# First stage of a hybrid encoder layer: memory layout of its loads, their order, and K blocks among the V tiles

## The chip, the cores and the metric

The kernel runs on all 8 cores of one Trainium2 chip. The metric is the device time in microseconds of the slowest core. The cores exchange nothing: each has its own 2048 tokens and a halo of 512 on both sides (the batch has two sequences of 8192 tokens, four cores each).

## What is computed

One encoder layer: a combined input projection, neighbourhood attention (group A, 8 heads of 64), a bidirectional gated recurrence (group B, 4 heads of 128), an output projection and a LayerNorm. The change touches only the first stage of group A and the loads of inputs.

```python
def hybrid_layer(x, layer, w_in, b_in, rpb, ...):
    h = jnp.einsum('btd,de->bte', x, w_in) + b_in            # 1024 -> 4608
    q_a, k_a, v_a, g_a, q_h, z_fwd, z_bwd, i_h, g_h = jnp.split(h, split_at, axis=-1)
    o_a = neighbourhood_attention(heads_a(q_a), heads_a(k_a), heads_a(v_a), rpb)
    o_a = o_a * jax.nn.silu(g_a)
    ...                                                      # o_h: HGRN2, two directions
    y = jnp.einsum('bte,ed->btd', jnp.concatenate([o_a, o_h], axis=-1), w_out) + b_out
    r = (DEEPNORM_ALPHA * x + y).astype(jnp.float32)
    ...                                                      # LayerNorm
```

Attention: the tokens are a grid 64 wide. A query sees a window of 8 rows by 16 columns. Queries are taken in blocks of 16 columns (j = 0 to 3), each with 32 columns of keys.

## The kernel before, in words

**Data.** Inputs lie in device memory in f32 and are turned into bf16 by the load itself, which is why they are issued from GpSimd (the POOL queue). XT holds x transposed: six groups of 512 tokens, each 128 partitions x 8 slices k of the 1024 channels x 512 tokens. Groups 1 to 4 are the core's own tokens, groups 0 and 5 its halo. W[0] to W[4] hold 512 columns of a weight as 128 x 8 x 512. In memory xT is [1024, 3072] and w_in [1024, 4608], so a partition's part of a load is eight separate pieces of 2 KB (1 KB for half a group).

**Order of the loads** (GpSimd, one queue): half of group 0 (xg0h), the V weights in two halves (wv), groups 1 to 4, half of group 5 (xg5l), then K, Q and gate weights (wk, wq, wg), whole. SyncE issues the loads without a conversion: constants, the V bias BVA, and the tables of the attention bias (STG, f32, 896 KB each, one buffer; ScalarE turns each into an exp table T16, line 534, and only then may the next one come).

**First stage.** ScalarE gathers columns of XT into XS (line 546, two V tiles per kt, three buffers). TensorE runs 20 V tiles (block8, line 229: 8 matmuls of 128 x 512), waiting on s_axs for XS. VectorE adds the bias into VX (line 769). Then follow K blocks 0 to 4 of head pair 0 (kblk, lines 241 to 253; block 0 covers the two half groups with 16 short matmuls, line 247), copied out by kevac (line 782), then the first Q block. All these blocks and the gate blocks take turns in a ring of two PSUM banks, PR[0] and PR[1]: a block waits until the one two before it has been copied out. VX holds V for j = 0 and 3; for j = 1 and 2 it is shifted by partitions with small copies inside the on-chip memory: 16 DMAs for each j (lines 1198 and 1199), in two halves that wait for 10 and 20 finished V tiles (s_vva), all issued from SyncE. They signal vx1 and vx2.

**Attention.** 16 units u: head pair u // 4, column block JO[u % 4] = 0, 3, 1, 2. A unit runs on TensorE: one or two K blocks of the next head pair, scores 1, the next Q block, values 0, scores 2, the next gate block, values 1, scores 0 of the next unit, values 2. ScalarE: exp of the scores (line 577), qevac (line 555), egate (line 562), and in three units of four a new table (line 534, two halves). Unit 2 first uses vx1, unit 3 first uses vx2. At the start of unit 1 (once values of unit 0 are done, s_pv) GpSimd loads the other halves of groups 0 and 5 (xg0l, xg5h), at unit 2 the weights wi into W[0]. Both are used only by group B, after unit 15.

**After that.** Group B, output projection and LayerNorm, whose loads wait for events of the computation and not for a fixed time.

Of the kernel before, what the change touches and what calls it, by code (L numbers as in the profile page):

```python
# [14 lines left out]
DM = 1024  # L15
# [45 lines left out]
def build_nc():  # L61
    nc = bass.Bass("TRN2", target_bir_lowering=False)
    d_xT = nc.dram_tensor("xT", [DM, NTOK], F32, kind="ExternalInput").ap()
    d_xN = nc.dram_tensor("xN", [NLOC, DM], F32, kind="ExternalInput").ap()
    d_win = nc.dram_tensor("w_in", [DM, 4608], F32, kind="ExternalInput").ap()
    d_wout = nc.dram_tensor("w_out", [DM, DM], F32, kind="ExternalInput").ap()
    d_bout = nc.dram_tensor("bout", [1, DM], F32, kind="ExternalInput").ap()
# [125 lines left out]
    with ExitStack() as es:  # L193
# [11 lines left out]

        kbank, qbank, gbank = [(20 + i) % 2 for i in range(5)], [25 % 2], [26 % 2]
        at = 27
        for u in range(15):
# [3 lines left out]
            gbank.append((at - 1) % 2)  # L212

        @block.tensor
        def _(e):
# [15 lines left out]

            e.wait_ge(S["wv"], 32)
            for t in range(20):
                e.wait_ge(S["axs"], t + 1)
                b = ring()
                block8(PR[b][:, :], lambda k: XS[t // 2 % 3][:, k, t % 2, :], lambda k: W[0][:, k, :], S["av"])
                rel[b] = ((S["vva"], t + 1),)
            nk = [0]

            def kblk(hp, i):
                b = ring()
                w = lambda k: W[1][:, k, hp * 128:(hp + 1) * 128]
# [494 lines left out]
        def _(e):  # L738
# [9 lines left out]
            for d in range(2):  # L748
# [15 lines left out]
                            op1=ALU.add).then_inc(S["der"], 1)  # L764
            e.wait_ge(S["bva"], 16)
            for t in range(20):
                e.wait_ge(S["av"], t + 1)
                c = (t // 2 * 4 + 3 * (t % 2)) * 512
                e.tensor_tensor(out=VX[:, c:c + 512], in0=PR[t % 2][:, :], in1=BVA[:, :], op=ALU.add).then_inc(S["vva"], 1)  # L769

            nk = [0]
# [319 lines left out]
        def _(e):  # L1091
            def loadw(slot, src, c0, sig, k0=0, k1=8):
                e.dma_start(out=W[slot][:, k0:k1, :], in_=src[:, k0:k1, c0:c0 + 512]).then_inc(S[sig], 16)  # L1093

            def loadx(g, c0, c1, sig):
                e.dma_start(out=XT[:, g, :, c0:c1], in_=xTv[:, :, g * 512 + c0:g * 512 + c1]).then_inc(S[sig], 16)
# [57 lines left out]
            for n in range(0, 45):  # L1154
# [26 lines left out]
        def _(e):  # L1181
            e.dma_start(out=CST[:, :], in_=d_cst[:, :]).then_inc(S["cst"], 16)
            e.dma_start(out=BVA[:, :], in_=d_bva[:, :]).then_inc(S["bva"], 16)

# [4 lines left out]

            VXv = VX[:, 0:40 * 512].rearrange("p (kt j c) -> p kt j c", j=4, c=512)  # L1190
            for half in range(2):
                e.wait_ge(S["vva"], 10 * (half + 1))
                ks = slice(5 * half, 5 * half + 5)
                for j, sig in ((1, "vx1"), (2, "vx2")):
                    n0 = 32 - KC0[j]
                    for r in range(4):
                        p = 32 * r
                        e.dma_start(out=VXv[p:p + n0, ks, j, :], in_=VXv[p + KC0[j]:p + 32, ks, 0, :]).then_inc(S[sig], 16)
                        e.dma_start(out=VXv[p + n0:p + 32, ks, j, :], in_=VXv[p:p + KC0[j], ks, 3, :]).then_inc(S[sig], 16)
            e.dma_start(out=BVH[:, :], in_=d_bvh[:, :]).then_inc(S["bvh"], 16)  # L1200
# [75 lines left out]
def _prep_inputs(x, w_in, b_in, rpb, lb_fwd_logits, lb_bwd_logits, hg_norm_gain, w_out, b_out, ln_gain, ln_bias):  # L1276
# [22 lines left out]
    for c in range(NCORES):  # L1299
# [25 lines left out]
```

## Time and profile before

| | us |
|---|---|
| median of 3 runs | 624.93 (622.11 to 625.84) |
| profiled execution, device time | 621.99 |
| its slowest core's span (core 2) | 620.4 |
| fastest core's span (core 1) | 615.0 |
| TensorE busy, core 2 | 497.7 (80%) |
| VectorE busy | 443.1 (71%) |
| ScalarE busy | 399.3 (64%) |

Times in the rows count from the start of the core's span. Sizes and GB/s of a load with a conversion count the bytes that land (bf16); twice as many are read from memory.

### The profile page before, as it was taken

How to read it: one execution, taken by the hardware profiler on the slowest of the kernel's cores; microseconds unless marked ns; L12 is line 12 of the kernel's file. 1: busy time of each engine (PE TensorE's matmuls, PEld its weight loads, DVE VectorE, ACT ScalarE, POOL GpSimd, SP SyncE). 2: the span in 40 equal slices, each digit the busy share in tenths (PEclk: the TensorE clock that was granted, in tenths of full speed). 3: DMA queues.
4: the chain of work that ended last, by engine and by line, in shares of the span. 5: the costliest groups of instructions: out<-in, count | busy, mean ns of one | idle time of the engine just before them, and what ended most of it. 6: DMA issues, size and time to landing. Idle time of an engine off the chain costs nothing.

```text
span 620.4 us, 11785 instructions; the slowest of 8 cores (615.0 to 620.4 us)
## 1 busy us (share of the span) xinstructions
PE 497.7 (80%) x3440; PEld 239.4 (39%) x3488; DVE 443.1 (71%) x821; ACT 399.3 (64%) x662; POOL 140.9 (23%) x124
## 2 busy tenths in 40 slices
PE   0889698999999777899999985567788998887890
PEld 0334254544544433344444442233333333333330
DVE  1233557788988856688788885467878988989674
ACT  2244157486777846678887786458868878885542
POOL 6000010000000110002211122020113546547576
PEclk9999989899999979999999997679799999999995
DMA  9999959231135680000000006400030221222334
GB/s 131 156 186 167 219 149 176 79 110 70 62 119 112 93 129 2 1 2 2 2 1 2 1 2 131 72 2 2 0 138 2 102 102 69 102 103 69 135 107 165
DMA packets 29805, 50.79 MB, mean 82 GB/s; under 512 B 1456, under 2 KB 23600, under 8 KB 29616
## 3 DMA queue, kind: packets, MB, share of 16 engines
q0 software_dynamic: 19808, 17.83, 21.0%
q1 hardware_dynamic: 9936, 32.22, 15.4%
q8 instruction: 30, 0.49, 0.3%
q14 instruction: 31, 0.25, 0.1%
HBM read 56.86 MB, written 8.39 MB: 105 GB/s over the span
## 4 chain that ended last, share of the span: by engine, by line
PE 39%; ACT 21%; issue 15%; DVE 13%; DMA 7%; POOL 2%; DVEq 1%; ACTq 1%; another core or an unknown queue 1%; POOLq 0%; SPq 0%
PE pr L229 15%; PE ps L229 10%; DMA xt<-xT 6%; PE pv L458 5%; ACT x L613 3%; ACT x L611 3%; ACT px L577 3%; ACT sig L615 3%; DVE y L893 2%; ACT x L617 2%; PE pv L448 1%; PE pv L304 1%; ACT ket L623 1%; DVE ke L920 1%; PE pr L247 1%
## 5 line engine op out<-in xcount | busy, mean ns | idle before, releaser
L229 PE MATMUL ps<-xt,w 128*128 128x512 bf16 x548 | 143.2, 404 | 2.1 <-issue 0.8
L229 PE MATMUL pr<-xt,w 128*128 128x512 bf16 x374 | 91.4, 390 | 6.0 <-DMA w<-w_in 4.2
L229 PEld LDWEIGHTS ps<-xt,w 128*128 128x128 bf16 x576 | 56.9, 103 | 64.0 <-issue 15.5
L1151 POOL TENSOR_TENSOR s<-yr,cm 128x384 bf16<-128x384 f32 x32 | 26.4, 826 | 195.7 <-DVE yr L967 195.7
L611 ACT ACTIVATE x<-ps,der 128x512 f32<-128x512 f32 x40 | 27.5, 687 | 66.3 <-PE ps L229 54.2
L229 PE MATMUL pr<-w,xs 128*128 128x512 bf16 x157 | 38.1, 401 | 22.2 <-DMA w<-w_in 17.3
L577 ACT ACTIVATE px<-ps 128x928 f32<-128x928 f32 (+1 forms) x48 | 46.0, 959 | 11.4 <-PE ps L279 11.3
L229 PEld LDWEIGHTS pr<-xt,w 128*128 128x128 bf16 x384 | 34.8, 100 | 47.1 <-issue 11.9
L229 PE MATMUL pr<-w,xt 128*128 128x512 bf16 x187 | 44.6, 380 | 1.6 <-DVE vh L881 1.1
L769 DVE TENSOR_TENSOR vx<-pr,bva 128x512 bf16<-128x512 f32 x20 | 13.8, 692 | 40.4 <-PE pr L229 40.4
L893 DVE TENSOR_TENSOR_SCAN y<-m,x 128x512 f32<-128x512 bf16 x20 | 24.5, 1225 | 24.3 <-ACT x L617 24.3
L1145 POOL TENSOR_SCALAR s<-yc,cm 128x128 bf16<-128x128 f32 x32 | 24.4, 763 | 63.3 <-ACT cm L637 63.3
L304 PE MATMUL pv<-p,vx 128*64 128x176 bf16 (+5 forms) x640 | 30.0, 232 | 10.1 <-DVE p L822 7.6
L546 ACT ACTIVATE xs<-xt 128x1024 bf16<-128x1024 bf16 x20 | 19.5, 1043 | 28.8 <-DMA xt<-xT 28.8
L1166 POOL TENSOR_TENSOR lnb<-lnb,lnp 128x1024 f32<-128x1024 f32 x15 | 35.4, 2358 | 6.9 <-ACT lnb L695 6.9
L895 DVE TENSOR_TENSOR_SCAN y<-x,m 128x512 f32<-128x512 f32 x20 | 24.7, 1236 | 16.4 <-ACT x L617 16.4
L1177 POOL TENSOR_TENSOR lnb<-lnb,lnp 128x1024 f32<-128x1024 f32 x15 | 35.6, 2372 | 2.2
L1093 POOL DMA_DIRECT2D w<-w_in x10 | 8.6, 877 | 118.8 <-PE pr L229 92.1
L617 ACT ACTIVATE x<-sig,der 128x512 f32<-128x512 f32 x40 | 32.6, 815 | 3.7
L458 PE MATMUL pv<-w,oa 128*128 128x512 bf16 x111 | 33.2, 382 | 0.1
L782 DVE TENSOR_SCALAR kx<-pr,cst 128x512 bf16<-128x512 f32 (+1 forms) x48 | 29.1, 656 | 5.7 <-PE pr L229 3.6
L304 PEld LDWEIGHTS pv<-p,vx 128*64 128x64 bf16 x640 | 23.1, 112 | 25.6 <-issue 25.2
(124 smaller groups left out, 1013.7 us busy)
## 6 DMA issues: line engine op xcount, KB each, us to landing
stg<-tab SPq DMA_DIRECT2D x12, 896.0 KB, 4.8
w<-w_in POOLq DMA_DIRECT2D x8, 1024.0 KB, 15.5
lnb<-xN SPq DMA_DIRECT2D x16, 512.0 KB, 3.3
out<-lnb SPq DMA_DIRECT2D x15, 512.0 KB, 2.6
xt<-xT POOLq DMA_DIRECT2D x4, 1024.0 KB, 30.0
xt<-xT POOLq DMA_DIRECT2D x4, 512.0 KB, 9.5
w<-w_out POOLq DMA_DIRECT2D x2, 1024.0 KB, 13.2
vx<-vx SPq DMA_DIRECT2D x16, 120.0 KB
```

Of the source, the lines that this page charges most:

```text
L229: ins = e.matmul(out, lhsT=lhs(k), rhs=rhs(k), start=(k == 0), stop=(k == 7))
L304: ins = e.matmul(PV[u % 2][64 * hh:64 * hh + 64, nd, q0:q0 + w], lhsT=lhs, rhs=P16[i][:, hh, c:c + w], start=(i == 0 and x == 0), stop=(i ...
L458: ins = e.matmul(out, lhsT=lhs, rhs=w[:, c, :], start=(c == 0), stop=(c == 7))
L577: e.activation(out=PX[x % 2][:, :, 0:w], in_=PS[:, :, 0:w], func=AF.Exp, scale=0.125).then_inc(S[("exa", "exb", "exc")[i]], 1)
L611: e.activation(out=x, in_=BZ, func=AF.Exp, scale=-1.0, bias=dc(D_NZ + 4 * d + h)).then_inc(S["ae"], 1)
L617: e.activation(out=x, in_=SIG[z % 2][:, :], func=AF.Ln, scale=dc(D_OML + 4 * d + h), bias=dc(D_LB + 4 * d + h)).then_inc(S["alf"], 1)
L782: ins = e.tensor_scalar(out=dst[:, 2 * aa:2 * aa + 2, r0 * 32:(r0 + nr) * 32].rearrange("p b (r c) -> p b r c", c=32), in0=bass.AP(PR[b], ...
L893: e.tensor_tensor_scan(out=y[:, :], data0=M64[:, :], data1=x[:, 1:513], initial=0.0, op0=ALU.mult, op1=ALU.add).then_inc(S["vsc"], 1)
L895: e.tensor_tensor_scan(out=y[:, :], data0=x[:, 0:512], data1=M64[:, :], initial=0.0, op0=ALU.add, op1=ALU.mult).then_inc(S["vsc"], 1)
L1151: e.tensor_tensor(out=S16[n % 2][:, m1 * 128:m1 * 128 + 384].rearrange("p (m c) -> p m c", m=3), in0=YR[:, :, :], in1=CM[n % 2][:, m1:m1 + ...
L1166: e.tensor_tensor(out=b[:, :], in0=b[:, :], in1=LNP[:, 0:DM], op=ALU.mult).then_inc(S["gga"], 1)
L1177: e.tensor_tensor(out=b[:, :], in0=b[:, :], in1=LNP[:, DM:2 * DM], op=ALU.add).then_inc(S["gbi"], 1)
```

## The change

It does five things. (1) The host lays x and all weights out so that what a partition gets in one load is one contiguous row (16 KB of f32 for a group or a weight, 8 KB for half a group). (2) K, Q and gate weights of group A are stored by head pair, and the columns of pair 0 are loaded apart (wk, wq, wg, a quarter each; K's right behind group 1), the other three quarters last (wkr, wqr, wgr). (3) K blocks 1 to 4 of head pair 0 run behind V tiles 5, 9, 13 and 17; block 0 stays behind V tile 19. (4) The shift copies for j = 2 go on GpSimd's queue, those for j = 1 stay on SyncE's. (5) xg0l and xg5h are loaded at unit 5 in place of unit 1, wi at unit 7 in place of unit 2; BVA waits for xg0h.

```diff
-    d_xT = nc.dram_tensor("xT", [DM, NTOK], F32, kind="ExternalInput").ap()
+    d_xG = nc.dram_tensor("xG", [4, 128, 8, 512], F32, kind="ExternalInput").ap()
+    d_xE = nc.dram_tensor("xE", [4, 128, 8, 256], F32, kind="ExternalInput").ap()
-    d_win = nc.dram_tensor("w_in", [DM, 4608], F32, kind="ExternalInput").ap()
+    d_win = nc.dram_tensor("w_in", [9, 128, 4096], F32, kind="ExternalInput").ap()
...
+    WF = [w[:, :, :].rearrange("p a b -> p (a b)") for w in W]
+    WP = [w.rearrange("p (q k c) -> p q k c", q=4, k=8) for w in WF]
...
+        def vshift(e, j, sig):
+            VXv = VX[:, 0:40 * 512].rearrange("p (kt j c) -> p kt j c", j=4, c=512)
+            n0 = 32 - KC0[j]
+            for half in range(2):
+                e.wait_ge(S["vva"], 10 * (half + 1))
+                ks = slice(5 * half, 5 * half + 5)
+                for r in range(4):
+                    p = 32 * r
+                    e.dma_start(out=VXv[p:p + n0, ks, j, :], in_=VXv[p + KC0[j]:p + 32, ks, 0, :]).then_inc(S[sig], 16)
+                    e.dma_start(out=VXv[p + n0:p + 32, ks, j, :], in_=VXv[p:p + KC0[j], ks, 3, :]).then_inc(S[sig], 16)
...
-            e.wait_ge(S["wk"], 16)
-            for i in range(5):
-                kblk(0, i)
+            e.wait_ge(S["wv"], 32)
+            for t in range(20):
+                vtile(t)
+                if t == 5:
+                    e.wait_ge(S["wk"], 16)
+                if t in (5, 9, 13, 17):
+                    kblk(0, (t - 1) // 4)
+            kblk(0, 0)
             e.wait_ge(S["wq"], 16)
             qblk(0)
...
+                if u == 0:
+                    e.wait_ge(S["wkr"], 16)
...
+                if u == 3:
+                    e.wait_ge(S["wqr"], 16)
...
+                if u == 3:
+                    e.wait_ge(S["wgr"], 16)
...
             loadx(0, 256, 512, "xg0h")
-            loadw(0, win, 1024, "wv", 0, 4)
-            loadw(0, win, 1024, "wv", 4, 8)
-            for g in range(1, 5):
+            loadw(0, d_win[2], "wv", 0, 2048)
+            loadw(0, d_win[2], "wv", 2048, 4096)
+            loadx(1, 0, 512, "xg1")
+            loadw(1, d_win[1], "wk", 0, 1024)
+            for g in range(2, 5):
                 loadx(g, 0, 512, f"xg{g}")
             loadx(5, 0, 256, "xg5l")
-            loadw(1, win, 512, "wk")
-            loadw(2, win, 0, "wq")
-            loadw(3, win, 1536, "wg")
+            loadw(2, d_win[0], "wq", 0, 1024)
+            loadw(3, d_win[3], "wg", 0, 1024)
+            loadw(1, d_win[1], "wkr", 1024, 4096)
+            loadw(2, d_win[0], "wqr", 1024, 4096)
+            loadw(3, d_win[3], "wgr", 1024, 4096)
             e.memset(VX[:, 40 * 512:], 1.0).then_inc(S["ipool"], 1)
+            vshift(e, 2, "vx2")
...
-                if u == 1:
-                    e.wait_ge(S["pv"], 3)
+                if u == 5:
+                    e.wait_ge(S["pv"], 15)
                     loadx(0, 0, 256, "xg0l")
                     loadx(5, 256, 512, "xg5h")
-                if u == 2:
-                    e.wait_ge(S["pv"], 6)
+                if u == 7:
+                    e.wait_ge(S["pv"], 21)
                     e.wait_ge(S["av"], 20)
-                    loadw(0, win, 3584, "wi")
+                    loadw(0, d_win[7], "wi")
...
+            e.wait_ge(S["xg0h"], 16)
             e.dma_start(out=BVA[:, :], in_=d_bva[:, :]).then_inc(S["bva"], 16)
```

How the change moves instructions, at the two places where it matters. TensorE, the end of the V tiles before: w_55 are the V weights, w_56 those of K, w_57 of Q; rows with an L247 are the K block of the two half groups.

```order
L229 MATMUL pr<-w_55,xs_83 128x512 x16
L229 MATMUL pr<-w_55,xs_81 128x512 x16
L247 MATMUL pr<-xt,w_56 128x256 x16
L229 MATMUL pr<-xt,w_56 128x512 x32
L229 MATMUL pr<-xt,w_57 128x512 x8
```

TensorE, the same place now (line 229 has become 243, line 247 has become 260):

```order
L243 MATMUL pr<-xt,w_56 128x512 x8
L243 MATMUL pr<-w_55,xs_82 128x512 x16
L243 MATMUL pr<-w_55,xs_83 128x512 x16
L243 MATMUL pr<-xt,w_56 128x512 x8
L243 MATMUL pr<-w_55,xs_81 128x512 x16
L260 MATMUL pr<-xt,w_56 128x256 x16
L243 MATMUL pr<-xt,w_57 128x512 x8
```

The four long K blocks (8 matmuls each) have left their place behind the last V tile, and each stands behind four V tiles; the number of matmuls is the same.

GpSimd's queue before, from the first load to the first one of the attention units (w_58 are the gate weights):

```order
L1096 DMA xt<-xT 128x8x256
L1093 DMA w_55<-w_in 128x4x512 x2
L1096 DMA xt<-xT 128x8x512 x4
L1096 DMA xt<-xT 128x8x256
L1093 DMA w_56<-w_in 128x8x512
L1093 DMA w_57<-w_in 128x8x512
L1093 DMA w_58<-w_in 128x8x512
L1107 MEMSET vx 128x64
L1096 DMA xt<-xT 128x8x256 x2
```

GpSimd's queue now, the same stretch up to the first shift copies:

```order
L1121 DMA xt<-xE 128x8x256
L1117 DMA w_55<-w_in 128x2048 x2
L1121 DMA xt<-xG 128x4096
L1117 DMA w_56<-w_in 128x1024
L1121 DMA xt<-xG 128x4096 x3
L1121 DMA xt<-xE 128x8x256
L1117 DMA w_57<-w_in 128x1024
L1117 DMA w_58<-w_in 128x1024
L1117 DMA w_56<-w_in 128x3072
L1117 DMA w_57<-w_in 128x3072
L1117 DMA w_58<-w_in 128x3072
L1136 MEMSET vx 128x64
```

Whole groups and weights have become single rows per partition; the half groups keep eight pieces in their destination. Behind these rows stand 16 shift copies (lines 226 and 227), which have left SyncE's queue.

## Rows read from the trace of the kernel before

**Rows 1.** The page: 40 slices of the span, 15.5 us each, core 2
```profile
DMA  9999959231135680000000006400030221222334
GB/s 131 156 186 167 219 149 176 79 110 70 62 119 112 93 129 2 1 2 2 2 1 2 1 2 131 72 2 2 0 138 2 102 102 69 102 103 69 135 107 165
```

**Rows 2.** Waits before 130 us, core 2: total us, times, longest
```profile
ACT xs L546 <- DMA xt<-xT: 28.8, 5, 11.2
PE pr L229 <- DMA w<-w_in: 21.6, 2, 17.3
...
ACT t L534 <- DMA stg<-tab: 1.7, 1, 1.7
```

**Rows 3.** Timeline of ACT, core 2: start us, us busy, what [idle before <-releaser]
```profile
10.10 2.00 ACT L546 ACTIVATE xs<-xt 128x1024 bf16<-128x1024 bf16 x2 [4.14 <-DMA xt<-xT]
23.26 3.89 ACT L546 ACTIVATE xs<-xt 128x1024 bf16<-128x1024 bf16 x4 [11.15 <-DMA xt<-xT]
30.85 3.89 ACT L546 ACTIVATE xs<-xt 128x1024 bf16<-128x1024 bf16 x4 [3.70 <-DMA xt<-xT]
40.37 3.89 ACT L546 ACTIVATE xs<-xt 128x1024 bf16<-128x1024 bf16 x4 [5.63 <-DMA xt<-xT]
48.47 5.78 ACT L546 ACTIVATE xs<-xt 128x1024 bf16<-128x1024 bf16 x6 [4.20 <-DMA xt<-xT]
...
104.52 0.95 ACT L534 ACTIVATE t<-stg 128x896 bf16<-128x896 f32 x1 [1.69 <-DMA stg<-tab]
```

**Rows 4.** Timeline of PE, core 2, same columns
```profile
17.31 6.55 PE L229 MATMUL pr<-w,xs 128*128 128x512 bf16 x16 [17.31 <-DMA w<-w_in]
...
49.77 10.52 PE L229 MATMUL pr<-w,xs 128*128 128x512 bf16 x47 [1.03 <-DVE vx L769]
60.13 1.91 PE L247 MATMUL pr<-xt,w 128*128 128x256 bf16 x16
...
67.51 3.61 PE L229 MATMUL pr<-xt,w 128*128 128x512 bf16 x16 [0.16 <-DVE kx L782]
72.16 0.38 PE L279 MATMUL ps<-qt,kx 64*128 64x176 bf16 x6 [1.04 <-ACT qt L555]
76.78 3.57 PE L229 MATMUL pr<-xt,w 128*128 128x512 bf16 x8 [4.24 <-DMA w<-w_in]
80.15 2.48 PE L247 MATMUL pr<-xt,w 128*128 128x256 bf16 x16
...
108.66 5.07 PE L229 MATMUL pr<-xt,w 128*128 128x512 bf16 x15 [0.18 <-issue]
...
119.93 1.92 PE L247 MATMUL pr<-xt,w 128*128 128x256 bf16 x16
...
156.06 1.92 PE L247 MATMUL pr<-xt,w 128*128 128x256 bf16 x16
```

**Rows 5.** DMA queue of the GpSimd loads, 10 to 30 us: packets, MB, share
```profile
q0 software_dynamic: 3157, 3.17, 115.6%
```

**Rows 6.** DMA in 40 slices of 430 to 480 us, and its queue
```profile
GB/s 0 7 0 0 0 0 0 0 0 0 0 0 0 0 0 0 0 52 383 416 413 406 33 7 0 0 0 0 0 0 0 0 0 13 0 0 0 0 0 0
...
q1 hardware_dynamic: 576, 2.10, 11.8%
```

**Rows 7.** The page, groups of instructions: busy us, mean ns of one, idle before
```profile
L782 DVE TENSOR_SCALAR kx<-pr,cst 128x512 bf16<-128x512 f32 (+1 forms) x48 | 29.1, 656 | 5.7 <-PE pr L229 3.6
```

**Rows 8.** Tile vx before 110 us: duration ns min/median/max, first and last start
```profile
L1198 SPq DMA_DIRECT2D vx<-vx x16: 685/742/988, 56.4 to 80.7; - x16
```

**Rows 9.** Timeline of POOL, core 2
```profile
89.89 1.75 POOL L1096 DMA_DIRECT2D xt<-xT  x2 [78.54 <-PE pv L304]
```

**Rows 10.** Timeline of PE, core 0
```profile
81.47 2.41 PE L247 MATMUL pr<-xt,w 128*128 128x256 bf16 x16
...
118.62 1.92 PE L247 MATMUL pr<-xt,w 128*128 128x256 bf16 x16
```

**Rows 11.** Span and clock of core 0
```profile
core 0: 620.1 us, clock 0.944
```

More of the change, by code:

```diff
@@ L183, in dc @@
         return DER[:, i:i + 1]
-    names = ("cst bva bvh bout lnp wv wk wq wg wi wqh wzf wzb wgh wo0 wo1 xg0h xg0l xg5l xg5h xg1 xg2 xg3 xg4 "
+    names = ("cst bva bvh bout lnp wv wk wq wg wkr wqr wgr wi wqh wzf wzb wgh wo0 wo1 xg0h xg0l xg5l xg5h xg1 xg2 xg3 xg4 "
              "tab vx1 vx2 xn0 xn1 xn2 xn3 so0 so1 so2 so3 "
@@ L202, in nk_of, with vbank @@
             return 0 if u // 4 == 3 else (2 if u % 4 == 3 else 1)
-        kbank, qbank, gbank = [(20 + i) % 2 for i in range(5)], [25 % 2], [26 % 2]
+        def vbank(t):
+            return (t + max(0, (t - 2) // 4)) % 2
+        kbank, qbank, gbank = [(6 + 5 * i) % 2 for i in range(4)] + [24 % 2], [25 % 2], [26 % 2]
         at = 27
@@ L230, in block8, with vtile @@
                 ins.then_inc(sig, 1)
-            e.wait_ge(S["wv"], 32)
-            for t in range(20):
+            def vtile(t):
                 e.wait_ge(S["axs"], t + 1)
@@ L242, in kblk @@
                 b = ring()
-                w = lambda k: W[1][:, k, hp * 128:(hp + 1) * 128]
+                w = lambda k: WP[1][:, hp, k, :]
                 if i == 0:
@@ L259, in qblk @@
                 b = ring()
-                block8(PR[b][:, :], lambda k: W[2][:, k, (u // 4) * 128:(u // 4) * 128 + 128], lambda k: cols(k, JO[u % 4]), S["aq"])
+                block8(PR[b][:, :], lambda k: WP[2][:, u // 4, k, :], lambda k: cols(k, JO[u % 4]), S["aq"])
                 rel[b] = ((S["qev"], u + 1),)
@@ L764, in _ @@
                             op1=ALU.add).then_inc(S["der"], 1)
[L765 to L769, printed above, removed]
             nk = [0]
@@ L791, in kevac @@
                     wins(KX[hp % 2], 4 + 8 * (i - 1), 0, 8).then_inc(S["kev"], 1)
-            for i in range(5):
-                kevac(0, i)
+            e.wait_ge(S["bva"], 16)
+            for t in range(20):
+                e.wait_ge(S["av"], t + 1)
+                c = (t // 2 * 4 + 3 * (t % 2)) * 512
+                e.tensor_tensor(out=VX[:, c:c + 512], in0=PR[vbank(t)][:, :], in1=BVA[:, :], op=ALU.add).then_inc(S["vva"], 1)
+                if t in (5, 9, 13, 17):
+                    kevac(0, (t - 1) // 4)
+            kevac(0, 0)
             def gcopy(u):
@@ L1091, in _, with loadw @@
         def _(e):
-            def loadw(slot, src, c0, sig, k0=0, k1=8):
-                e.dma_start(out=W[slot][:, k0:k1, :], in_=src[:, k0:k1, c0:c0 + 512]).then_inc(S[sig], 16)
+            def loadw(slot, src, sig, c0=0, c1=4096):
+                e.dma_start(out=WF[slot][:, c0:c1], in_=src[:, c0:c1]).then_inc(S[sig], 16)
             def loadx(g, c0, c1, sig):
-                e.dma_start(out=XT[:, g, :, c0:c1], in_=xTv[:, :, g * 512 + c0:g * 512 + c1]).then_inc(S[sig], 16)
+                src = d_xG[g - 1] if 0 < g < 5 else d_xE[(g // 5) * 2 + c0 // 256]
+                e.dma_start(out=XT[:, g, :, c0:c1], in_=src).then_inc(S[sig], 16)
@@ L1113, in _ @@
                     loadx(0, 0, 256, "xg0l")
                     loadx(5, 256, 512, "xg5h")
-                if u == 2:
-                    e.wait_ge(S["pv"], 6)
+                if u == 7:
+                    e.wait_ge(S["pv"], 21)
                     e.wait_ge(S["av"], 20)
-                    loadw(0, win, 3584, "wi")
+                    loadw(0, d_win[7], "wi")
                 if u == 11:
                     e.wait_ge(S["ak"], 20)
-                    loadw(1, win, 2048, "wqh")
+                    loadw(1, d_win[4], "wqh")
@@ L1122, in _ @@
                 if u == 13:
                     e.wait_ge(S["tabx"], 24)
-                    loadw(4, win, 2560, "wzf")
+                    loadw(4, d_win[5], "wzf")
                 if u == 14:
                     e.wait_ge(S["aq"], 16)
-                    loadw(2, win, 3072, "wzb")
+                    loadw(2, d_win[6], "wzb")
                     e.wait_ge(S["ag"], 16)
-                    loadw(3, win, 4096, "wgh")
+                    loadw(3, d_win[8], "wgh")
                 if u == 15:
@@ L1168, in _ @@
                     e.wait_ge(S["pz"], 20)
-                    loadw(4, wout, 0, "wo0")
+                    loadw(4, d_wout[0], "wo0")
                     e.wait_ge(S["pq"], 16)
-                    loadw(1, wout, 512, "wo1")
+                    loadw(1, d_wout[1], "wo1")
                 if n == 21:
@@ L1188, in _ @@
             e.dma_start(out=STG[:, :], in_=d_tab[1]).then_inc(S["tab"], 16)
[L1190 to L1199, printed above, removed]
+            vshift(e, 1, "vx1")
             e.dma_start(out=BVH[:, :], in_=d_bvh[:, :]).then_inc(S["bvh"], 16)
@@ L1282, in _prep_inputs, with slots, pairs @@
     lbf = np.asarray(lb_fwd_logits, np.float32)
+    def slots(w):
+        return w.reshape(8, 128, w.shape[1] // 512, 512).transpose(2, 1, 0, 3)
+    def pairs(s):
+        return s.reshape(128, 8, 4, 128).transpose(0, 2, 1, 3).reshape(128, 4096)
+    ws = slots(w_in0)
+    w_in0 = np.ascontiguousarray(np.stack([pairs(ws[i]) if i in (0, 1, 3) else ws[i].reshape(128, 4096) for i in range(9)]))
+    w_out0 = np.ascontiguousarray(slots(w_out0).reshape(2, 128, 4096))
     lbb = np.asarray(lb_bwd_logits, np.float32)
@@ L1307, in _prep_inputs @@
         cst[:, C_TM:C_TM + NT] = ((tpos >= 0) & (tpos < SEQ)).astype(np.float32)
+        xk = xT.reshape(8, 128, 12, 256).transpose(2, 1, 0, 3)
+        xG = np.ascontiguousarray(xT.reshape(8, 128, 6, 512).transpose(2, 1, 0, 3)[1:5])
+        xE = np.ascontiguousarray(xk[[0, 1, 10, 11]])
         in_maps.append({
-            "xT": xT, "xN": np.ascontiguousarray(x[bb, t0:t0 + NLOC, :]), "w_in": w_in0, "w_out": w_out0,
+            "xG": xG, "xE": xE, "xN": np.ascontiguousarray(x[bb, t0:t0 + NLOC, :]), "w_in": w_in0, "w_out": w_out0,
             "bout": bout, "bva": bva, "bvh": bvh, "cst": cst, "lnp": lnp, "tab": tabs[s],
```

7 lines of the change are left out of this document (2 added, 5 removed).

## Prediction

> **What bounds the kernel now.** I read the page's slices first, then the waits of the first 130 us, then the order of events on ScalarE and TensorE there. The slices [rows 1] show the DMA engines full (9) in the first five slices, 0 to 77.5 us, with only 2 to 6 tenths in most later ones. The waits [rows 2] say who pays: ScalarE stands 28.8 us for x, TensorE 21.6 us for weights, and the first table wait of attention costs 1.7 us. ScalarE starts on a group of x when it lands, at 10.10, 23.26, 30.85, 40.37 and 48.47 [rows 3], and TensorE follows about 1.3 us later (48.47 to 49.77 in [rows 4]; I use 1.3 throughout). TensorE [rows 4] starts at 17.31, its first 16 matmuls take 6.55 us at the lower of its clocks for the most part, then it follows x. Only the last six V tiles run free: 49.77 to 60.13, so 1.73 us for a block of eight matmuls. Six more blocks (five K, one Q) end at 67.51 + 3.61 = 71.12. Then it waits for the gate weights, the last of the queue, until 76.78, and runs on at 1.2 GHz: 3.57 us for a block, 2.48 for the next where 1.92 is usual. So the stage is bound by its loads up to 49 us, by TensorE to 71, by a load to 77.
>
> From unit 4 on the attention doesn't depend on when it began: unit 4 starts at 119.93, unit 8 at 156.06 [rows 4], 36.1 us for four units. The first four take 119.93 - 80.15 = 39.8 us: 1.7 us is the late table (104.52 in [rows 3]), another 1.67 the block pair at 108.66 that takes 5.07 us after the pause in place of some 3.4. What is gained by unit 4 stays to the end, as later loads wait for events.
>
> **The change part by part.** Time of a 2.1 MB group (f32 bytes read): from 10.10 to 30.85 wv, xg1 and xg2 landed, 20.75 / 3 = 6.9 us each, 303 GB/s [rows 3].
>
> *Long rows.* Bounds: nothing gained, 6.9 us; or the best rate of the trace, the LayerNorm inputs with 4 KB pieces, 406 to 416 GB/s [rows 6], so 5.1 us. The packets speak for a fixed part: 2 KB read takes 1.156 x 20 x 16 / 3157 = 117 ns of an engine [rows 5], 4 KB 0.118 x 50 x 16 / 576 = 164 ns [rows 6] (a ninth of the latter are tiny ones). Twice the bytes for 1.4 times the time would give 4.9 us, but there the cores don't all read at one time and nothing is converted. I take a middle, 6.1 us (345 GB/s). The HBM Reference of the Trainium skill, "Specifications (TRN2)", gives each of the two cores of a memory domain about 358 GB/s when both stream; the 406 to 416 GB/s of [rows 6] are above that, and by the page a group would take 5.9 us and the sum would be 0.3 us lower.
>
> *When things land* (core 2): xg0h 0.7 earlier than 10.10, since BVA's 0.26 MB no longer run ahead, so 9.4. Then wv with BVA 9.4 + 6.1 + 0.7 = 16.2; xg1 22.3; K's quarter (0.52 MB, 1.5) 23.8; xg2 29.9; xg3 with a table (0.92 MB, 2.4) 38.4; xg4 44.5; xg5l 49.2 (half group, short pieces: about 4.7).
>
> *TensorE.* First two V tiles 16.2 + 6.55 = 22.75; the third needs xg1 and starts at 22.3 + 1.3 = 23.6. From there 18 V tiles, 5 K blocks and Q are 24 x 1.727 = 41.5 us, to 65.1, if nothing waits. Nothing does: V tile 6 comes at 32.2 (xg2 + 1.3 = 31.2), tile 10 at 40.9 (39.7), tile 14 at 49.5 (45.8). The moved K blocks fill what were pauses for x. Their copy is two operations of some 0.7 us [rows 7], 1.4 us, below the 1.73 of the V tile that follows, so the two banks suffice. Q ends 71.12 - 65.1 = 6.0 us earlier.
>
> *After Q.* Scores 0 end 1.4 us later as before (72.54 against 71.12), then the gate block goes on at once: its quarter of the weights has landed by about 52. Unit 0's K block starts at 66.5 + 1.9 = 68.4, in place of 80.15, if wkr is there: 49.2 + two quarters 3.0 + wkr 4.6 + second table 2.4 and part of the shift copies 1.5 gives 60.7. The full clock takes the block from 2.48 to 1.92. I leave that 0.5 out, as I count from K start to K start.
>
> *Shift copies.* A copy's issue took 0.74 us on SyncE [rows 8], and a load's on GpSimd 0.9 [rows 9], so the second eight of j = 2, issued from 60.4, are out by 68 and land behind wgr; all of the queue, 18.9 MB read and 1.3 MB of copies, ends by about 80. Behind them on GpSimd's queue stand only the half groups, now at unit 5. Unit 3 needs vx2 at about 100, unit 2 needs vx1 at about 90. Cost nothing. The State Buffer page of the Trainium skill (SBUF — State Buffer, "The DVE blocks DMA trap (SWDGE)") warns that VectorE's two-port modes starve descriptors written by GpSimd. The issues at 89.89, in full attention, took 0.9 us each [rows 9], so I see none of it; by the page vx2 would come later, still with 20 us of room.
>
> *Later halo loads and wi.* Unit 2's table no longer competes with wi: the first four units take 36.1 in place of 39.8 us, 3.7 gained. At unit 5 the half groups meet a table load, as in unit 1 before, where no table was waited for: the only such wait is that of unit 2 [rows 2]. Unit 6's table is asked for while they run; I charge 0.5. Unit 7 loads no table, so wi is free.
>
> *Sum.* Core 2 reaches unit 4 at 68.4 + 36.1 = 104.5 in place of 119.93: 15.4, less 0.5, 14.9. Core 0 is the one that counts: unit 0 began at 81.47, unit 4 at 118.62 [rows 10], so it had only 37.15 us there. Its unit 0 began 1.3 us later than core 2's, for the most part through the last load; I leave it 0.5 of that, so unit 4 comes at about 105.0. It gains 13.6 - 0.5 = 13.1, and ends at 607.0 of 620.1, core 2 at 605.5 [rows 11]. The slowest span falls from 620.4 to 607.0, by 13.4. The profiled execution had 621.99, so it would be 608.6; the median of the runs is 624.93, 2.9 above it, and 624.93 - 13.4 = 611.5.
>
> **Rivals.** *Long rows give nothing (6.9 us a group).* For it: in the first stage all cores read at once, and 117 ns may be memory and not packet. Then wv lands 17.0, xg1 23.9, xg2 32.5, xg3 41.8; V tile 10 starts 43.1, and 14 blocks of 1.73 remain: Q ends 67.3, 2.2 later. 613.7 us.
>
> *Best rate (5.1 us).* wv 15.2, and TensorE never waits after it: 21.75 + 41.5 = 63.2, 1.9 earlier. 609.6 us.
>
 The third table, asked for at about 76, may meet wgr and the copies, another the half groups in unit 5 or 6. Each such wait costs up to what it did at 104.52, 1.7 us and 1.67 of the lower clock: 611.5 + 3.4 = 614.9 us. DMA: Bandwidth & Descriptors of the Trainium skill ("Queues, rings and completion order") states such turns. In the trace a table beside pieces of 1 KB was late once, by the 1.7 us, which is milder than that rule would have it with long rows.
>
> *Slower than before.* Rows of 16 KB, eight to an engine, converted on the way, move slower than 2 KB pieces. The place is wkr, before unit 0: at the old rate it lands at 41.8 (xg3) + 6.9 + 4.7 + 3.4 + 5.2 + 2.4 + 2.5 = 66.9 (xg4, xg5l, two quarters, wkr, a table, copies), and unit 0 is ready for it at 70.6. For no gain unit 0 would have to start at 80.15 + 3.7 = 83.9, so the loads from 9.4 on must take (83.9 - 9.4) / (66.9 - 9.4) = 1.30 times as long. From a rate 23% lower on the change is a loss; at 35% lower it is 98 - 84 = 14 us, 639. Against it: the 4 KB pieces, which are faster per byte.
>
> **How the numbers follow.** Forecast (middle rate, no new table wait) 50%; best rate 12%; no gain from long rows 17%; late tables 14%; slower 4%; the rest, 3%, is something that I don't see. Range 607 to 617: the best rate less 2.6 us, since before's runs spread from 622.1 to 625.8, and late tables on top of the old rate (613.7 + 3.4). That leaves out the slow case and some of each tail, 2 in 10 at most. One per cent, about what a measurement of this kernel tells from no change, is 6.2 us: all cases but the slow one are below 618.7. Faster 0.91, same 0.06, slower 0.03.
>
> **What would show it.** Right: ScalarE's starts on x near 22.3, 29.9, 38.4 and 44.5; TensorE without a pause over 1 us from 24 to 65; no wait for a weight after the first; unit 0's short K block near 68.4 and unit 4's near 104.5; no table wait over 1 us. Wrong: pauses for x at V tile 10 (old rate), unit 0's K block waiting for wkr (slow rows), a table wait in units 0 to 6, or values waiting for a shift copy in unit 2 or 3.

## Result and the profile after

The changed kernel takes 621.52 us (median of 13 runs, 620.27 to 624.23) against 624.53 for the kernel before in the same comparison: a ratio of 0.996, interval 0.9948 to 0.9972. It is some 2.5 us (0.4%) faster, not 13. The profiled execution's slowest span is 620.0 us (core 7; 620.4 before); the others lie between 613.2 and 618.9.

The page's slices of core 7, to be held against [rows 1]:

```profile
PE   0699959998998787899999984577788998887890
...
PEclk9999988998999979999999998668889999999996
DMA  8999963095135560000000006300040221231324
GB/s 131 175 193 170 211 129 119 2 189 127 62 119 126 99 110 2 1 2 2 2 1 2 1 2 147 57 2 2 1 137 1 103 103 70 101 104 69 126 113 170
```

The DMA engines are as full in the first five slices as before, have 6 tenths in the sixth, which ends at 93 us, and 3 in the seventh, where the half groups had made it 9. TensorE works without a gap from 25 us to 83, so its fifth slice has risen from 6 tenths to 9, but now it has a slice of 5 tenths in the sixth place, 77.5 to 93 us, where it had 9. What the first stage gained is spent there. TensorE on core 7, as in [rows 4]: start, busy, what, idle before and its releaser.

```profile
17.98 4.92 PE L243 MATMUL pr<-w,xs 128*128 128x512 bf16 x16 [17.98 <-DMA w<-w_in]
25.36 7.07 PE L243 MATMUL pr<-w,xs 128*128 128x512 bf16 x32 [2.46 <-ACT xs L570]
32.26 1.89 PE L243 MATMUL pr<-xt,w 128*128 128x512 bf16 x8
...
63.74 1.91 PE L260 MATMUL pr<-xt,w 128*128 128x256 bf16 x16
65.49 1.89 PE L243 MATMUL pr<-xt,w 128*128 128x512 bf16 x8
...
70.46 1.91 PE L260 MATMUL pr<-xt,w 128*128 128x256 bf16 x16
...
93.13 0.57 PE L297 MATMUL ps<-qt,kx 64*128 64x176 bf16 x6 [6.85 <-ACT px L601]
...
95.46 3.59 PE L243 MATMUL pr<-xt,w 128*128 128x512 bf16 x8
...
115.72 1.92 PE L260 MATMUL pr<-xt,w 128*128 128x256 bf16 x16
```

Long blocks with pr<-xt,w between 32 and 58 are the moved K blocks (one is shown, at 32.26). The K block of the two half groups comes at 63.74, Q at 65.49, ending at 67.4; unit 0's K block follows at 70.46, in place of 80.11 on this core before. Then, in unit 1, a pause of 6.85 us, and a block at 1.2 GHz behind it (3.59 us). Unit 4 begins at 115.72: units 0 to 3 took 45.3 us, where [rows 4] has 39.8 for core 2. ScalarE says what was waited for (compare [rows 3]):

```profile
9.31 2.00 ACT L570 ACTIVATE xs<-xt 128x1024 bf16<-128x1024 bf16 x2 [3.60 <-DMA xt<-xE]
24.05 3.89 ACT L570 ACTIVATE xs<-xt 128x1024 bf16<-128x1024 bf16 x4 [12.74 <-DMA xt<-xG]
31.20 3.90 ACT L570 ACTIVATE xs<-xt 128x1024 bf16<-128x1024 bf16 x4 [3.26 <-DMA xt<-xG]
38.65 3.90 ACT L570 ACTIVATE xs<-xt 128x1024 bf16<-128x1024 bf16 x4 [3.55 <-DMA xt<-xG]
47.24 5.79 ACT L570 ACTIVATE xs<-xt 128x1024 bf16<-128x1024 bf16 x6 [4.70 <-DMA xt<-xG]
...
75.19 0.94 ACT L558 ACTIVATE t<-stg 128x896 bf16<-128x896 f32 x1
...
76.91 0.95 ACT L558 ACTIVATE t<-stg 128x896 bf16<-128x896 f32 x1
...
91.15 0.95 ACT L558 ACTIVATE t<-stg 128x896 bf16<-128x896 f32 x1 [7.25 <-DMA stg<-tab]
```

The first rows are the starts on the groups of x, the last three the tables. Both halves of the second table have been turned by 77.9; the buffer is free and SyncE asks for the third at once. In the chain of waits that is one piece (start, us):

```profile
76.03 0.99 ACT px L601
77.02 0.85 ACT t L558
77.93 13.14 DMA stg<-tab
```

13.1 us for a table that takes 5.5 us as a median over the page. All cores wait for it, 4.0 to 7.8 us, 6.6 on the mean of the eight. What the engines moved in that time, by queue (packets, landed MB, share of 16 engines), core 7, 0 to 90 us:

```profile
q0 software_dynamic: 4704, 10.75, 74.5%
q1 hardware_dynamic: 2299, 4.80, 22.8%
```

and the kernel before, core 2, 0 to 88 us, up to the request for the third table:

```profile
q0 software_dynamic: 10416, 9.44, 79.6%
q1 hardware_dynamic: 3600, 5.22, 22.1%
```

The same bytes: 1.3 MB of shift copies have gone from the second queue to the first, and the third table (0.92 MB) has come in. 15.6 MB against 14.7, and a mean rate that is hardly higher. The busy times by stretch say so (the last two columns are the DMA share and GB/s), first the kernel before, then the changed one:

```profile
0.00:88.00 88.00, 60.19 (x302) 27.32 (x308) 29.17 (x60) 29.03 (x32) 9.96 (x16) 0.96 1.02 167
```

```profile
0.00:90.50 90.50, 64.38 (x388) 30.43 (x388) 35.68 (x70) 33.44 (x38) 18.46 (x35) 0.99 0.97 173
```

So at some 170 GB/s landed the engines need 90 us for all that is asked for up to and including the third table. Before, that table was asked for at 88.19, when the rest had just drained. Now it is asked for at 77.9, with work still ahead of it. Whose work that is shows in what landed between the request and the table's landing, on core 7: 1.9 MB, of which only 0.08 by GpSimd's queue. The rest is SyncE's own: the last of its shift copies, a bias of 0.26 MB (BVH) asked for at 76.07, and the table. From 80 to 85 us:

```profile
q1 hardware_dynamic: 570, 0.85, 94.8%
q0 software_dynamic: 14, 0.02, 3.0%
```

The weights have passed by then. Whether it is they that kept SyncE's queue back, or its own copies that hold the table, is what the experiments ask.

### The profile page after: what moved, and what is told of

Its sections match the earlier page's. It is cut to its first block, busy times and chain, and to the rows that moved or that the text cites. A ratio compares the mean times of both kernels' runs of the same rounds, so it can differ in the third digit from the quotient of the medians.

```text
span 620.0 us, 11842 instructions; the slowest of 8 cores (613.2 to 620.0 us)
## 1 busy us (share of the span) xinstructions
PE 501.6 (81%) x3488; PEld 239.4 (39%) x3488; DVE 442.9 (71%) x821; ACT 399.6 (64%) x662; POOL 147.2 (24%) x143
## 4 chain that ended last, share of the span: by engine, by line
PE 42%; ACT 18%; DVE 14%; issue 13%; DMA 9%; POOL 2%; DVEq 1%; ACTq 1%; POOLq 0%; SPq 0%
PE pr L243 17%; PE ps L243 11%; DMA stg<-tab 5%; PE pv L482 5%; DMA xt<-xG 3%; ACT x L637 3%; ACT x L635 3%; ACT sig L639 2%; DVE y L917 2%; ACT px L601 2%; ACT x L641 2%; DVE ke L944 2%; PE pv L322 2%; PE pv L472 1%; DVE p L846 1%
## 5 line engine op out<-in xcount | busy, mean ns | idle before, releaser
L243 PE MATMUL ps<-xt,w 128*128 128x512 bf16 x576 | 149.7, 407 | 0.0
L243 PE MATMUL pr<-xt,w 128*128 128x512 bf16 x384 | 94.0, 391 | 0.0
L635 ACT ACTIVATE x<-ps,der 128x512 f32<-128x512 f32 x40 | 27.5, 687 | 67.3 <-PE ps L243 51.7
L243 PE MATMUL pr<-w,xs 128*128 128x512 bf16 x160 | 37.2, 389 | 20.4 <-DMA w<-w_in 18.0
L1207 POOL TENSOR_TENSOR lnb<-lnb,lnp 128x1024 f32<-128x1024 f32 x15 | 35.7, 2381 | 2.4 <-POOL lnb L1196 0.4
L846 DVE TENSOR_TENSOR p<-px,t 128x992 bf16<-128x992 f32 x16 | 19.0, 1191 | 21.0 <-ACT px L601 21.0
L482 PE MATMUL pv<-w,oa 128*128 128x512 bf16 x112 | 33.6, 382 | 0.1
```

The costliest lines, as they stand in the source:

```text
L243: ins = e.matmul(out, lhsT=lhs(k), rhs=rhs(k), start=(k == 0), stop=(k == 7))
L482: ins = e.matmul(out, lhsT=lhs, rhs=w[:, c, :], start=(c == 0), stop=(c == 7))
L635: e.activation(out=x, in_=BZ, func=AF.Exp, scale=-1.0, bias=dc(D_NZ + 4 * d + h)).then_inc(S["ae"], 1)
L846: e.tensor_tensor(out=p[:, :, 0:496], in0=px[:, :, 0:496], in1=tab[:, :, 400:896], op=ALU.mult).then_inc(sig, 1)
L1207: e.tensor_tensor(out=b[:, :], in0=b[:, :], in1=LNP[:, DM:2 * DM], op=ALU.add).then_inc(S["gbi"], 1)
```

## Experiments

Each row of ScalarE or TensorE below is from the slowest core of that run's profile. "Ratio" is that to the kernel before, with its 95% interval. The third table's wait is the mean of eight cores.

**Where the table's wait comes from.** Three theories: *volume* (all that was asked for passes first), *queue* (the table stands behind SyncE's own copies), *turns* (the engines serve the queues row by row, and 12 KB rows of weights crowd out a table of 7 KB rows). First the last weights in short pieces:

```diff
-            loadw(1, d_win[1], "wkr", 1024, 4096)
...
+            for slot, i, sig in ((1, 1, "wkr"), (2, 0, "wqr"), (3, 2, "wgr")):
+                e.dma_start(out=WF[slot][:, 1024:4096].rearrange("p (a b) -> p a b", b=512),
+                            in_=d_rest[i][:, :, 0:512]).then_inc(S[sig], 16)
```

> The changed kernel, with its last three weight loads (wkr, wqr, wgr) read from a padded source in pieces of 2 KB in place of rows of 12 KB; same bytes, same order. Theory 'turns': SyncE's copies and the table get a far larger share, the table lands by about 84, the time falls by 6 to 8 us. Theories 'volume' and 'queue': the wait in unit 1 stays within 1 us of what it was (4 to 8 us on the cores), the time within 1 us, perhaps a little slower.

```profile
89.11 0.95 ACT L559 ACTIVATE t<-stg 128x896 bf16<-128x896 f32 x1 [4.16 <-DMA stg<-tab]
```

Ratio 0.9945 (0.9922 to 0.9968), the wait 5.3 us in place of 6.6. Row length has a small share in it at most; *turns* isn't the cause.

All copies on GpSimd's queue, so that none stands ahead of the table (the first removed line and the added ones are GpSimd's, the last one SyncE's):

```diff
-            vshift(e, 2, "vx2")
+            VXv = VX[:, 0:40 * 512].rearrange("p (kt j c) -> p kt j c", j=4, c=512)
+            for half in range(2):
+                e.wait_ge(S["vva"], 10 * (half + 1))
+                ks = slice(5 * half, 5 * half + 5)
+                for j, sig in ((1, "vx1"), (2, "vx2")):
...
-            vshift(e, 1, "vx1")
```

> The changed kernel, with the shift copies for both j on GpSimd's queue, so that no copy stands ahead of the third table on SyncE's. Theory 'queue' (the table waits behind SyncE's copies, which the weights slow): the table lands by about 84 us, the wait of 4 to 8 us in unit 1 goes, and the time falls by 6 to 9 us. Theory 'volume' (all bytes asked for before the table pass at one rate, whatever their order on the queues): the table's wait shrinks by the part of the copies that now comes behind it, 1 to 3 us. Theory 'turns' (each DMA engine takes a row of each queue in turn, 12 KB of weights against 7 KB of table): the table, asked at about 70 to 78, still comes slowly; wait 3 us or more.

```profile
90.10 0.95 ACT L558 ACTIVATE t<-stg 128x896 bf16<-128x896 f32 x1 [5.65 <-DMA stg<-tab]
```

Ratio 0.9969 (0.9955 to 0.9983). The wait is 4.1 us, 2.5 less: it shrinks as *volume* has it and doesn't go as *queue* has it. Units 4 to 7 lost most of what units 0 to 3 gained here (37.4 to 39.8 us, with a table wait of 0.8 to 1.9 us; why it grew is not shown), so the time is that of the changed kernel. The other way round, both j on SyncE:

> The changed kernel, with the shift copies for both j on SyncE's queue, as before the change. Theory 'queue': 32 copies ahead of the table in place of 16, so the third table is asked for later (issue of the second half from 64 to 78 us or later) and lands 2 us or more later than in the changed kernel: time up by 2 to 4 us. Theory 'volume': the same bytes end at the same time, time within 1 us of the changed kernel.

```profile
93.95 0.95 ACT L558 ACTIVATE t<-stg 128x896 bf16<-128x896 f32 x1 [8.24 <-DMA stg<-tab]
```

Ratio 0.9978 (0.9964 to 0.9992), about 1 us above the changed kernel with overlapping intervals; the wait is 8.1 us, 1.5 more. That is between the two expectations. Each 16 copies ahead of the table on its own queue cost it 1.5 to 2.5 us: a part, not the cause.

The last two weight loads out of the first queue:

```diff
-            loadw(2, d_win[0], "wqr", 1024, 4096)
-            loadw(3, d_win[3], "wgr", 1024, 4096)
...
+                if u == 1:
+                    e.wait_ge(S["pv"], 3)
+                    loadw(2, d_win[0], "wqr", 1024, 4096)
+                    loadw(3, d_win[3], "wgr", 1024, 4096)
```

> The changed kernel, with the last two weight loads (wqr and wgr, 3.1 MB read) issued at unit 1 in place of the first queue. Theory 'volume': 3.1 MB at 300 GB/s is 10 us of the DMA engines out of the table's way; copies and table finish by about 80, the wait in unit 1 falls under 1 us, and the time falls by 7 to 9 us against the changed kernel (to about 613). The two loads may then make the next table late, by 0 to 3 us. Theory 'queue' gives a part of this only (SyncE's copies still stand ahead): 3 to 5 us. Theory 'turns' gives the same gain in unit 1, but a late table in unit 2, 3 us or more, as two loads with 12 KB rows run beside it.

```profile
84.27 0.94 ACT L558 ACTIVATE t<-stg 128x896 bf16<-128x896 f32 x1
...
96.92 0.95 ACT L558 ACTIVATE t<-stg 128x896 bf16<-128x896 f32 x1 [3.88 <-DMA stg<-tab]
```

Unit 1's table is there in time (84.27, no wait; 0.3 us on one of the cores, none on seven), and the next is late by 2.7 to 5.1 us. Ratio 0.9923 (0.9898 to 0.9949), 618.52 us. 3.1 MB less ahead of it cures the third table, as *volume* says, and the two loads then meet the fourth. So the time falls by some 2.3 us against the changed kernel, not by the 7 to 9 expected. The fourth table's wait, over 3 us on seven cores, is what *turns* expected; *volume* had 0 to 3. This run doesn't separate the two there.

So they must go where no table is due. A unit u with u % 4 = 3 loads none. (The third and fourth tables are turned at 85.35 and 94.03 below, with no wait.) Units 0 to 3 need only pair 1's quarter of the K weights, unit 3 that of Q and gate:

```diff
-            loadw(1, d_win[1], "wkr", 1024, 4096)
-            loadw(2, d_win[0], "wqr", 1024, 4096)
-            loadw(3, d_win[3], "wgr", 1024, 4096)
+            loadw(1, d_win[1], "wkr", 1024, 2048)
+            loadw(2, d_win[0], "wqr", 1024, 2048)
+            loadw(3, d_win[3], "wgr", 1024, 2048)
...
+                if u == 3:
+                    e.wait_ge(S["pv"], 9)
+                    loadw(1, d_win[1], "wk2", 2048, 4096)
+                    loadw(2, d_win[0], "wq2", 2048, 4096)
+                    loadw(3, d_win[3], "wg2", 2048, 4096)
```

> The changed kernel, with only pair 1's quarters of the K, Q and gate weights in the first queue (wkr, wqr, wgr of 0.52 MB read each), and pairs 2 and 3 (3 x 1.05 MB) loaded at the start of unit 3, in which no table is loaded. Theory 'volume' (what is asked for before the third table decides when it lands, and the loads can be moved to where no table is due): no table wait over 1 us in units 1 to 3, unit 4's K block near 107 us on all cores (113 to 117 before this edit), time near 613. Theory 'queue' (SyncE's copies ahead of the table): copies still stand ahead, a wait of 2 to 4 us stays in unit 1, time near 617.

```profile
85.35 0.94 ACT L564 ACTIVATE t<-stg 128x896 bf16<-128x896 f32 x1
...
94.03 0.94 ACT L564 ACTIVATE t<-stg 128x896 bf16<-128x896 f32 x1
```

```profile
65.30 1.91 PE L260 MATMUL pr<-xt,w 128*128 128x256 bf16 x16
...
72.02 1.91 PE L260 MATMUL pr<-xt,w 128*128 128x256 bf16 x16
...
107.75 1.92 PE L260 MATMUL pr<-xt,w 128*128 128x256 bf16 x16
```

Ratio 0.981 (0.9792 to 0.9828), 612.62 us. No core waits for a table before unit 4, units 0 to 3 take 35.7 us on all eight (72.02 to 107.75 here), against 42.2 to 45.4 in the changed kernel. That is some 9 us of the time, from moving 3.1 MB of reads to unit 3. SyncE's 16 copies and BVH stand ahead of the third table as before; asked for at 79.49 on core 7, it lands in 5.6 us. So what held it was the volume ahead of it on both queues together, and not its place behind the copies alone. (What BVH's 0.26 MB cost by itself was not tried.)

**The half groups at unit 5.** Unit 6 has a table wait in nearly every one of these runs. That part of the change alone, on the kernel before:

> The kernel before, with one part of the change alone: the half groups loaded at unit 5 and wi at unit 7. By my forecast's step units 0 to 3 fall to 36.2 us on every core (36.2 to 39.8 before) and the time by 2 to 3 us. If the half groups at unit 5 cost what they seem to cost in the changed kernel (units 4 to 7 at 36.5 to 38.9 us), most of it is given back: 0 to 1.5 us.

```profile
139.79 0.95 ACT L534 ACTIVATE t<-stg 128x896 bf16<-128x896 f32 x1 [1.02 <-DMA stg<-tab]
```

Ratio 0.9959 (0.994 to 0.9977). Units 0 to 3 fall to 35.7 to 36.7 us, units 4 to 7 rise from 36.1 to between 36.7 and 37.5: of 2.6 us (mean of the cores) 1.1 are given back. The time falls by 2.6 us, more than the 0 to 1.5 expected, and as much as with the whole change (0.996). With the split weights, the half groups at unit 7 and wi at unit 11:

> As the kernel with pairs 2 and 3 at unit 3, and in addition the half groups at unit 7 in place of unit 5, and wi at unit 11 ahead of wqh: units in which no table is due next. The changed kernel has a table wait of 0.2 to 1.0 us at unit 6, and units 4 to 7 take 36.5 to 38.9 us in place of 36.1. If the half groups cause that, it goes, and the time is 0.5 to 2.5 us below the kernel without this edit, near 611. If not, units 4 to 7 stay as they are.

```profile
195.53 0.95 ACT L564 ACTIVATE t<-stg 128x896 bf16<-128x896 f32 x1 [2.51 <-DMA stg<-tab]
```

Units 4 to 7 are at 36.1 to 36.2 us, so the half groups were it. But a table at unit 12 is now late, beside wi and wqh. Ratio 0.9828 (0.9805 to 0.9851): no gain. Both at unit 7, in the kernel that came out best:

```diff
-                if u == 5:
-                    e.wait_ge(S["pv"], 15)
-                    loadx(0, 0, 256, "xg0l")
-                    loadx(5, 256, 512, "xg5h")
                 if u == 7:
                     e.wait_ge(S["pv"], 21)
+                    loadx(0, 0, 256, "xg0l")
+                    loadx(5, 256, 512, "xg5h")
```

> Pairs 2 and 3 at unit 3 as before, half groups and wi both at unit 7, wqh alone at unit 11. With the half groups at unit 5, units 4 to 7 took 36.5 to 37.5 us; with wi beside wqh at unit 11, a table at unit 12 came 0.5 to 2.5 us late. If both are put where no table is due, units 4 to 7 take 36.1 us and units 8 to 15 about 66 us, and the time is 1 to 2 us below the kernel with pairs 2 and 3 at unit 3: near 611.

```profile
core 0: 609.6 us, clock 0.951
...
core 2: 610.1 us, clock 0.951
core 3: 607.0 us, clock 0.954
```

Ratio 0.9801 (0.9783 to 0.9818), 611.72 us: units 4 to 7 at 36.1 to 36.2 us on all cores, spans 607.0 to 610.1. Against the split weights alone (0.981) the intervals overlap.

**What long rows and the moved blocks are worth.** In the changed kernel, x and the V weights are read from the old layout again, in the same order:

> The changed kernel, with the groups of x and the V weights read in the old layout (pieces of 2 KB, 1 KB for half groups); all the rest as changed. Theory 'rate': the long rows moved a group only some 3% faster (the GpSimd queue landed 3.28 MB in 10 to 30 us, 3.17 before), so ScalarE's starts on x come 0.3 to 1.5 us later and the time rises by at most 1 us over the changed kernel. Rival (my forecast's step): a group takes 6.9 in place of 6.1 us, and V tile 10 starts 2 to 3 us later, +2.2 us.

```profile
22.86 3.89 ACT L572 ACTIVATE xs<-xt 128x1024 bf16<-128x1024 bf16 x4 [12.44 <-DMA xt<-xT]
31.96 3.89 ACT L572 ACTIVATE xs<-xt 128x1024 bf16<-128x1024 bf16 x4 [5.21 <-DMA xt<-xT]
43.02 3.89 ACT L572 ACTIVATE xs<-xt 128x1024 bf16<-128x1024 bf16 x4 [7.16 <-DMA xt<-xT]
49.45 5.79 ACT L572 ACTIVATE xs<-xt 128x1024 bf16<-128x1024 bf16 x6 [2.54 <-DMA xt<-xT]
```

Ratio 1.0007 (0.999 to 1.0024): some 2.9 us above the changed kernel, and the intervals don't overlap, so in the time the rival came closer than *rate*. The landings don't show a slower rate, though. The second and third start on x are not later than with long rows (22.9 to 24.1 and 31.9 to 33.6 on the cores, 23.5 to 25.3 and 31.2 to 33.6 in the changed kernel). The fourth is, by 2.7 us on the mean: that is where the first table runs beside x. From its request to its landing that table takes 14.1 to 14.9 us on the cores of the changed kernel and 9.1 to 10.3 here. Core 2, changed kernel, then this run:

```profile
DMA to landing us min/median/max: 14.9/14.9/14.9
```

```profile
DMA to landing us min/median/max: 10.3/10.3/10.3
```

In 10 to 50 us all queues together landed 7.04 MB with long rows and 6.92 with short ones (means of the eight cores). So the rate depends on row length by 2% here; the shares of the two queues depend on it much more. How this comes to 2.9 us in the time is not shown: in the profiled execution, the fastest of this kernel's at 621.18 us, unit 4 begins only 0.7 us later on the mean. The same edit on the best kernel:

> The same kernel as the one with both at unit 7, with x and the V weights read in the old layout (pieces of 2 KB, 1 KB for half groups). In the changed kernel short rows brought xg3 2 to 3 us later, since the first table then took more of the engines, and cost about 2 us of the time. Expected: +1 to +2.5 us here too if long rows act through the table's share of the engines, 0 if they only seemed to act there, over 3 us if the rate itself depends on them.

```profile
...
32.38 3.89 ACT L578 ACTIVATE xs<-xt 128x1024 bf16<-128x1024 bf16 x4 [4.83 <-DMA xt<-xT]
43.01 3.89 ACT L578 ACTIVATE xs<-xt 128x1024 bf16<-128x1024 bf16 x4 [6.74 <-DMA xt<-xT]
...
```

Ratio 0.9812 (0.9796 to 0.9827) against 0.9801: not told apart, so the expected 1 to 2.5 us didn't come. TensorE, busy with K blocks, covers most of the later fourth group. And the best kernel with K blocks behind the V tiles again:

> The same kernel as the one with both at unit 7, with the four long K blocks back behind the last V tile (order of TensorE and VectorE as before the change). TensorE then waits for x again: xg4 at 48 to 49, V tile 14 at 50, Q's end at 50 + 12 x 1.73 = 71 to 72 in place of 67. By my forecast's step for the moved blocks the time rises by 4 to 5 us. Rival: the end of the stage is bound by loads, not by TensorE, and it rises by less than 2.

```profile
49.72 10.52 PE L243 MATMUL pr<-w,xs 128*128 128x512 bf16 x48 [1.58 <-ACT xs L574]
60.07 1.91 PE L260 MATMUL pr<-xt,w 128*128 128x256 bf16 x16
...
63.90 7.17 PE L243 MATMUL pr<-xt,w 128*128 128x512 bf16 x32 [0.19 <-DVE kx L804]
...
74.15 1.91 PE L260 MATMUL pr<-xt,w 128*128 128x256 bf16 x16
```

Ratio 0.9848 (0.983 to 0.9866), 614.52 us: 2.8 us slower. V tiles wait for x again (49.72), unit 0's K block starts at 72.9 to 75.4 in place of 69.4 to 72.3. Q ends at 71.1, as expected; the difference is less than expected because in the best kernel Q ends at about 68 (3.1 us ahead of unit 0's K block, as in the changed kernel), not at 67. The time falls between the 4 to 5 us of the forecast's step and the rival's less than 2.

## Why the prediction was wrong

*The bound of the first stage*: right. Loads to 49 us, TensorE to 71, a load to 77; the changes to those three gave what is below.

*Long rows, 6.1 us a group*: wrong. The V weights came at 17.98 on core 7, not at 16.2. From xg0h to xg4, mean of the eight cores, it took 37.2 us before and 38.1 now, of which K's quarter is some 1.6 and BVA 0.7: 4% faster in place of 12%. With short rows in the same order it took 39.5, also 4% more. My reading of packet times, 117 against 164 ns, took cost per packet for the limit. In 10 to 30 us GpSimd's queue landed 3.28 MB in 661 packets on core 7, and 3.17 MB in 3157 on core 2 before, so it wasn't. The HBM Reference of the Trainium skill ("Specifications (TRN2)") puts a core's share at about 358 GB/s when both of a pair stream. The changed kernel read 323 GB/s in 10 to 50 us (mean of the cores; twice what GpSimd's queue landed and once what SyncE's did), below it, and no run here shows what held it there. The rival "long rows give nothing" has Q's end at 67.3, measured 67.4, but by luck in part: it has TensorE wait for xg3, landed at 41.8, and V tile 10 start at 43.1. Measured, xg3 was there at 38.65, near the forecast's 38.4, and nothing waited. Q is late because V tile 2 is: xg1 came at 24.05, not 22.3, and V tile 2 started at 25.36, not 23.6.

*The moved K blocks and the quarters*: right in kind. TensorE ran from 25 us to the end of Q without a pause over 0.3 us, and unit 0 began right behind, at 70.46 (forecast 68.4, the rival 70.6); the other cores had no pause over 0.5 us and began unit 0 at 69.9 to 71.7. That is 9.7 us gained on core 7. On the mean of the cores unit 0's K block starts at 79.1 before, at 74.1 with the weights by head pair and the K blocks behind, and at 71.0 with the K blocks moved as well (last two from the best kernel's runs): 5 us come with the weights and all else that changed in the loads, 3 with the moved blocks.

*"The first four units take 36.1 in place of 39.8"*: here the prediction failed, as it put the third table's wait at nothing. GpSimd's queue ended near 82, not far from the forecast's 80, but SyncE's copies and the table behind them only at 91. I had worked out the queue's end, and the third table's request at 76 under the rivals, and didn't put the two together: 14.7 MB before it and its own 0.9, at 170 GB/s, land no earlier than 90 us, and unit 1 needs it at 84. The step forecast 3.7 us gained; measured are 5.7 lost on core 7, and some 6 on the mean of the cores. With 3.1 MB moved out of its way units 0 to 3 took 35.7 us, and the time, 612.62, was inside the range of 607 to 617.

*The rival "tables come late"*: the right event with the wrong mechanism and size. I gave it 14%, turns between queues as its cause, and 3.4 us. It cost 9.5 us (45.3 against the 35.7 of the split weights). Row lengths do shift shares between the queues in these runs: the first table, which nobody waits for, took 5 us longer beside long rows, and the third waited 1.3 us less with short last weights. DMA: Bandwidth & Descriptors of the Trainium skill ("Queues, rings and completion order") has the engines take turns between queues packet by packet; the runs agree with it in kind. But of the third table's 6.6 us it is 1.3.

*The half groups at unit 5, 0.5 us*: too small. Units 4 to 7 took 36.5 to 37.2 us on seven cores, 0.3 to 1.1 more than 36.1, with a table wait of 0.2 to 1.0 us. On core 7 they took 38.9: behind its wait of 0.94 us the block pair at 143.07 took 5.31 us in place of 3.63, at a mean granted clock of 0.68.

*Shift copies on GpSimd, nothing*: right for the waits it asks about. No values waited for vx1 or vx2, and GpSimd's issues took 0.6 us. Beside them SyncE's own took up to 3.4 us each. But the copies are bytes ahead of the third table: each 16 of them moved from SyncE's queue to GpSimd's took 1.5 to 2.5 us off its wait.

## What to carry to other kernels

When a stage bound by transfers is made shorter, what used to be asked for after the queue had drained is now asked for into it. Add up all bytes asked for ahead of the first transfer that has a deadline, with its own, and divide by the rate that the trace shows: that is about when it lands. The order of the queues and the length of rows moved it by 1 to 2.5 us here, the volume by 7. Then move out of its way what isn't needed yet, to stretches in which no deadline follows.

## What the runs showed of the hardware

Rows of 16 KB per partition and eight pieces of 2 KB were loaded at nearly the same rate with all eight cores reading and converting: 323 and 316 GB/s read in 10 to 50 us, mean of the cores, same order of loads. What the row length changed was the share of the queue beside it: a table of 0.92 MB took 14.1 to 14.9 us beside the long rows and 9.1 to 10.3 beside the short ones. A copy inside the on-chip memory costs its share of the same engines: 2.6 MB of them are a sixth of what lands in the first 90 us. And an issue on SyncE's queue, 0.7 to 0.8 us with little ahead of it, took up to 3.38 us while the engines were full.
